# First-chunk sums before GpSimd's transfers, cached memory in 24 pieces, one K/V unit one round later

**Trace summary.** How to read it: one execution, slowest core, us unless ns; L and a number is a source line. 1 busy time by engine, 2 the same in 40 slices (tenths; PEclk the granted TensorE clock), 3 DMA queues, 4 the chain that set the end, 5 groups by cost and what they waited for, 6 DMA issues and landing times.

```text
span 673.9 us, 12330 instructions; the slowest of 8 cores (663.9 to 673.9 us)
## 1 busy us (share of the span) xinstructions
PE 651.0 (97%) x5038; PEld 598.6 (89%) x5038; DVE 338.7 (50%) x985; ACT 120.0 (18%) x363; POOL 106.5 (16%) x129
## 2 busy tenths in 40 slices
PE   7799999999999999997999999999999999999997
PEld 7577868777888899987999999999999899999996
DVE  3689977465799702512433333453345143444444
ACT  1412000433310023120211111110011221111112
POOL 1758423104780001001000000000000010000000
PEclk8799999999999999997999999999999999999999
DMA  8971279996447798839888888878897378889882
GB/s 233 305 225 48 83 232 251 148 283 214 135 115 216 252 308 242 272 99 291 263 289 284 283 284 283 281 248 287 281 286 239 104 253 284 291 287 303 282 304 87
DMA packets 49719, 159.28 MB, mean 236 GB/s; under 512 B 6656, under 2 KB 13328, under 8 KB 48528
## 3 DMA queue, kind: packets, MB, share of 16 engines
q1 hardware_dynamic: 40512, 136.26, 63.4%
q0 software_dynamic: 3280, 15.29, 9.1%
q10 hardware_dynamic: 5872, 6.96, 3.6%
HBM read 150.06 MB, written 9.35 MB: 237 GB/s over the span
## 4 chain that ended last, share of the span: by engine, by line
PE 88%; DMA 5%; DVE 2%; ACT 1%; POOL 1%; issue 1%; SPq 0%; ACTq 0%; POOLq 0%; DVEq 0%
PE PS L851 45%; PE PS L859 16%; PE PS L957 8%; PE PS L913 7%; DMA W<-in_w 3%; PE PS L874 2%; DMA WU<-in_w 2%; PE PS L1190 1%; PE PS L898 1%; PE PS L1152 1%; DVE X L693 1%; DVE XG L699 1%; PE PS L1049 1%; PE PS L1016 1%; PE PS L1129 1%
## 5 line engine op out<-in xcount | busy, mean ns | idle before, releaser
L851 PE MATMUL PS<-XG,W 128*128 128x136 f32 (+3 forms) x2048 | 248.0, 278 | 2.4 <-DVE XG L699 2.3
L851 PEld LDWEIGHTS PS<-XG,W 128*128 128x128 f32 x2048 | 241.2, 189 | 4.2 <-DVE XG L699 3.4
L859 PE MATMUL PS<-HID,W 128*128 128x136 f32 (+2 forms) x768 | 95.3, 277 | 0.0
L859 PEld LDWEIGHTS PS<-HID,W 128*128 128x128 f32 x768 | 91.2, 189 | 0.0
L773 DVE TENSOR_TENSOR G<-PS,RSTD 128x106 f32<-128x106 f32 (+1 forms) x44 | 11.7, 267 | 127.9 <-PE PS L851 122.5
L957 PE MATMUL PS<-XC,WU 128*128 128x320 f32 (+2 forms) x256 | 63.1, 408 | 3.1 <-DMA XC<-in_ctx 2.1
L957 PEld LDWEIGHTS PS<-XC,WU 128*128 128x128 f32 x256 | 46.8, 205 | 18.3 <-issue 4.2
L851 PE MATMUL PS<-MR,W 128*128 128x256 f32 x256 | 57.8, 382 | 0.0
L851 PEld LDWEIGHTS PS<-MR,W 128*128 128x128 f32 x256 | 47.9, 190 | 8.2 <-issue 1.2
L913 PE MATMUL PS<-W,MR 128*128 128x256 f32 x224 | 49.6, 381 | 0.0
L913 PEld LDWEIGHTS PS<-W,MR 128*128 128x128 f32 x224 | 42.2, 190 | 8.1 <-issue 2.5
(11 more groups left out here) (299 smaller groups left out, 709.7 us busy)
## 6 DMA issues: line engine op xcount, KB each, us to landing
W<-in_w SPq DMA_DIRECT2D x244, 512.0 KB, 5.6
KVB<-in_smemkv POOLq DMA_DIRECT2D x4, 1024.0 KB, 10.3
XC<-in_ctx SPq DMA_DIRECT2D x4, 640.0 KB, 15.4
scratch_uj<-UJ ACTq DMA_DIRECT2D x4, 532.0 KB, 12.1
UG<-scratch_uj POOLq DMA_DIRECT2D x8, 266.0 KB, 14.9
out_memkv<-KVS ACTq DMA_DIRECT2D x8, 256.0 KB, 8.4
TMR<-scratch_tm POOLq DMA_DIRECT2D x1, 2048.0 KB, 9.3
WU<-in_w SPq DMA_DIRECT2D x3, 512.0 KB, 10.0
```

The costliest lines, as they stand in the source:

```text
L851: mm = pe.matmul(out, w[:, k * P:(k + 1) * P], rhs(k), start=k == 0, stop=k == KT - 1)
L859: mm = pe.matmul(acc(o, h), w[:, o * P:(o + 1) * P], x, start=first and o % 3 == 0, stop=closes is not None, skip_group_check=True)
```

**Starting point.**

| | us |
|---|---|
| median of 3 runs | 675.16 (673.65 to 675.6) |
| the profiled execution's own time | 675.92 |
| its span, slowest core (7) | 673.9 |
| spans of cores 0 to 7 | 668.6, 663.9, 664.5, 673.7, 665.5, 670.7, 667.1, 673.9 |
| PE busy | 651.0 (97%) |
| DVE / ACT / POOL busy | 338.7 / 120.0 / 106.5 |
| mean DMA rate | 236 GB/s, 159.28 MB |

**Task.**

```
x: (frames, 1024)
layer 0: h = rms_norm(x); proj = h @ w_in
         y_a = s5_mixer(proj[:, :512])                  # state space, GLU
         y_b = swa_attention(rope(q), rope(k), v)       # 8 query heads, 2 K/V heads, with sinks
         x = x + concat(y_a, y_b) @ w_out
layer 1: B, C, V = split(rms_norm(x) @ w_in_odd); x = x + (B * conv3(C * V)) @ w_out_odd
each layer, after its mixer:
         h = rms_norm(x)
         x = x + cross_attention(h, mem_k, mem_v, wq, wo)   # 4 heads, 256 memory tokens
         h = rms_norm(x); up = h @ w_up                     # 2 x 2816 columns
         x = x + (silu(conv3(up[:, :2816])) * up[:, 2816:]) @ w_down
y = rms_norm(x)
mem_k, mem_v of the prompt = mem_prompt @ xattn_wkv, for both layers (outputs too);
those of the sample come from a cache: 2 layers x 1024 x 256 each
```

**Patch.**

- The first chunk's sums on GpSimd stand before its five transfers (`CR` to `DD`), and these no longer wait for the fourth input weight.
- The first chunk of context is issued from ScalarE's queue, `GMIX` from SyncE's.
- TensorE's total of chunk 0 comes after the first unit of chunk 1 instead of the last of chunk 0, and in chunks 1 to 3 where it was.
- Round 0 has two K/V units instead of three, and round 1 one ahead of `values` and two behind it.
- The transposes of the state space's input matrices use four PSUM banks (4, 5, 2, 3) instead of two.
- The cached memory: `KVB` of layer 0 in 8 pieces of 256 KB, each issued after one of the K/V units 22 to 29; `KVA` and `KVB` of layer 1 in 16 pieces of 256 KB, each issued after one of the steps 3 to 18 of layer 0's FFN instead of around its cross-attention.

```
-        s += kv(3 if i == 0 else 2 if i < NT else 1) + ([("values", i - 1)] if i else [])
+        s += kv(1 if i in (1, NT) else 2) + ([("values", i - 1)] if i else []) + kv(2 if i == 1 else 0)
...
# TensorE
+            def chunk_total(c):
+                pe.wait_ge(xsum, KT * (c + 1))
+                if c == 1:
+                    pe.wait_ge(xrs, 1)
+                if c > 1:
+                    pe.wait_ge(kv_copy, 2 * c - 2)
+                n = PCH[c].stop - PCH[c].start
+                pe.matmul(PS[:, 7, 0:n], ONES[:], ACC[:, c % 2, 0:n], start=True, stop=True).then_inc(xtot, 1)
...
-                    if t == (3, 2, 1, 1)[c]:
-                        pe.wait_ge(xsum, KT * (c + 1))
...
+                    if (c, t) == (1, 0):
+                        chunk_total(0)
+                    if c and t == (0, 2, 1, 1)[c]:
+                        chunk_total(c)
...
-                        if n >= 2:
-                            pe.wait_ge(par_act, n)
+                        if n >= 4:
+                            pe.wait_ge(par_act, n - 2)
...
-                            mm = pe.transpose(PS[:, 4 + n % 2, t * P:(t + 1) * P], ...
+                            mm = pe.transpose(PS[:, (4, 5, 2, 3)[n % 4], t * P:(t + 1) * P], ...
# SyncE
+            sp.dma_start(GMIX[:], a["cols"][:, 0:KT]).then_inc(gain_ld, 16)
             sp.dma_start(WU[0][:, 0:4 * P], a["w"][0][:, 0:4 * P]).then_inc(wu_ld[0], 16)
-            context_at(0, 0)
             sp.dma_start(WU[0][:, 4 * P:], a["w"][0][:, 4 * P:]).then_inc(wu_ld[4], 16)
-            context_at(0, 1)
# GpSimd
-            pool.wait_ge(wu_ld[3], 16)
+            summed(0)
             for t, nm in ((CR, "c_re"), (CI, "c_im"), (BR, "b_re"), (BI, "b_im"), (DD, "d_diag")):
                 pool.dma_start(t[:], a[nm]).then_inc(bc_ld, 16)
-            summed(0)
...
             for i in range(2):
-                pool.dma_start(KB0[:, i, :], a["smemkv"][i]).then_inc(kv_ld[0][i], 16)
+                for p in range(4):
+                    pool.wait_ge(w_used, NTH[KV_UNITS[22 + 4 * i + p]] + 1)
+                    pool.dma_start(KB0[:, i, 512 * p:512 * p + 512], a["smemkv"][i][:, 512 * p:512 * p + 512]).then_inc(kv_ld[0][i], 16)
+
+            folds("x0", 0)
+            folds("f0", 0)
...
-            for i in range(2):
-                pool.dma_start(KVA[1][i][:], a["memkv"][2 + i]).then_inc(kv_ld[1][i], 16)
-
-            folds("x0", 0)
-            for i in range(2):
-                pool.wait_ge(w_used, NTH["wo", 0, 4 * i] + 1)
-                pool.dma_start(KB1[:, i, :], a["smemkv"][2 + i]).then_inc(kv_ld[1][i], 16)
-            folds("f0", 0)
+            for f in range(16):
+                i, p = f // 8, f % 4
+                cols = slice(512 * p, 512 * p + 512)
+                pool.wait_ge(w_used, NTH["up", 0, f + 3, "gate"] + 1)
+                if f // 4 % 2:
+                    pool.dma_start(KB1[:, i, cols], a["smemkv"][2 + i][:, cols]).then_inc(kv_ld[1][i], 16)
+                else:
+                    pool.dma_start(KVA[1][i][:, cols], a["memkv"][2 + i][:, cols]).then_inc(kv_ld[1][i], 16)
# ScalarE
+            for h in range(2):
+                act.dma_start(XC[:, 4 * h:4 * h + 4, PCH[0]], a["ctx"][:, 4 * h:4 * h + 4, PCH[0]]).then_inc(x_ld[h], 16)
             act.preload_act_table_set("natural_log_exp_and_others")
-            act.dma_start(GMIX[:], a["cols"][:, 0:KT]).then_inc(gain_ld, 16)
```

More of the change, by code:

```diff
@@ L704, in blend @@
                 def blend(i, nm):
-                    dv.wait_ge(kv_ld[l][i], 16 * (1 + l))
+                    dv.wait_ge(kv_ld[l][i], 64 * (1 + l))
                     if l == 0:
@@ L1012, in turned @@
                     pe.wait_ge(*aa.at(f"yb{j - 1}"))
+                else:
+                    pe.wait_ge(par_act, 9)
                 for kv, x in enumerate("ab"):
@@ L1033, in transposes @@
                         n = 4 * ri + tq
-                        if n >= 2:
-                            pe.wait_ge(par_act, n)
+                        if n >= 4:
+                            pe.wait_ge(par_act, n - 2)
                         for t in range(4):
-                            mm = pe.transpose(PS[:, 4 + n % 2, t * P:(t + 1) * P], (PR, PI)[ri][:, 4 * tq + t].rearrange("p i c -> p (i c)"), IDENT[:])
+                            mm = pe.transpose(PS[:, (4, 5, 2, 3)[n % 4], t * P:(t + 1) * P], (PR, PI)[ri][:, 4 * tq + t].rearrange("p i c -> p (i c)"), IDENT[:])
                         mm.then_inc(par_pe, 1)
@@ L1145, in scores @@
                         pe.wait_ge(kv_copy, 24)
-                        pe.wait_ge(kv_ld[l][0], 16 * (1 + l))
+                        pe.wait_ge(kv_ld[l][0], 64 * (1 + l))
                     if h >= 2:
@@ L1184, in values @@
                         pe.wait_ge(kv_copy, 32)
-                        pe.wait_ge(kv_ld[l][1], 16 * (1 + l))
+                        pe.wait_ge(kv_ld[l][1], 64 * (1 + l))
                     pe.wait_ge(*ac.at(f"pt{h}"))
@@ L1534, in transposed @@
                     act.wait_ge(par_pe, n + 1)
-                    act.activation(BT[:, 4 * (n % 4):4 * (n % 4) + 4, n // 4, :], PS[:, 4 + n % 2, :].rearrange("p (t c) -> p t c", t=4), ACT.Copy).then_inc(par_act, 1)
+                    act.activation(BT[:, 4 * (n % 4):4 * (n % 4) + 4, n // 4, :], PS[:, (4, 5, 2, 3)[n % 4], :].rearrange("p (t c) -> p t c", t=4), ACT.Copy).then_inc(par_act, 1)
             def block_inputs(t):
```

**Predicted.** TensorE bounds the kernel, so only its idle and low-clock time on the slowest core can be won. About 11 us on core 7, limited by core 2, gave a 663 to 665 us span: 666 us, range 660.5 to 672.

**Outcome.** Slower: a run takes 1.4% more time than it did.

The changed kernel took 684.43 us (median; undisturbed runs 682.34 to 684.87) against 675.38 us (undisturbed runs 673.65 to 675.6); the ratio of the undisturbed runs is 1.0136, 95% interval 1.0104 to 1.0168: 9 us slower. The profiled execution had a span of 683.0 us on core 4.

The account below looks back on a forecast made before the run.

Parts of the forecast that it names:

- The sums no longer hold TensorE up at the start, 4 us won.: Start, core 7: TensorE's 4.1 us wait for GpSimd's sums of the first chunk goes; 4 us counted of 6.8.
- Low clock is won back with the wait.: Core 7, 23 to 44 us: a granted clock of 0.87 costs about 2.7 us; part is won, some low clock stays.
- The first context's wait of 2.1 us hardly moves.: Start, core 7: TensorE's 2.1 us wait for the first context stays nearly the same, as queues are full either way.
- Without big loads beside the output projection of cross-attention, 6.3 us are won on the slowest core.: Layer 0, core 7: moving the loads wins a 3.0 us weight-block wait and 3.3 us of low clock, all 6.3 us.
- The extra 4.2 MB mostly fit into the FFN, with 1 or 2 us lost.: Layer 0's FFN: 47 GB/s join 286 at share 0.85, up to 0.99; slack mostly holds, perhaps 1 or 2 us lost.
- The case named as the strongest way to a slower kernel: FFN: added bytes starve the weight ring, costing some 15 us against 11 won, 679 us; chance of slower 0.06.
- The slowest core then ends near the core that had no such waits.: Core 2, at 664.5 us against 673.9, wins only a few us; the slowest core ends near 663 to 665 us.
- Spreading the K/V units drops the wait of 0.8 us for the attention's output, and the transposes' bank waits as much.: First round, core 7: the 0.8 us wait for the attention's output goes, and the transposes' bank wait, about as much.

**Why the prediction was wrong.**

It said 666 us (660.5 to 672) and a faster kernel; the change made it 1.4% slower. Two steps failed: 4 us were to be won at the start, and 4.2 were lost on the mean of the eight cores (the mean core, below); 1 or 2 us were to be lost in layer 0's FFN, and 8.3 were. What each cause is worth shows against the kernel before, measured beside it (671.2 and 672.2 us): with TensorE's total of chunk 0 at its old place and all else changed the kernel took 672.9 us, with layer 1's loads of cached memory at their old places 678.4 us, and with both put back 671.2 us (a single run of each). So the late total is the main cause on the mean core, where putting it back brings the first scores 9.4 us earlier and moving the loads back is worth about 3.5 us in all. On the slowest core of the changed kernel's profile, core 4, the FFN weighs more: it took 13.6 us longer than before, the start 4.7.

- "The sums no longer hold TensorE up at the start, 4 us won." This is the first step that failed. The wait is gone and the sums were ready about 12 us earlier, but the total over them was put behind a unit of the next chunk, which TensorE reached later: it made the total at 25.07 us instead of 23.13 us (core 4). TensorE itself never needed that total; ScalarE's next squares and VectorE's chain of short operations did. Coming late, that chain ran beside GpSimd's sums of the last chunk and its scaling of weights, ten of its operations grew from about 0.2 us to between 0.5 and 1.9, and VectorE wrote the first slice of chunk 1 11 us later (60.4 against 49.4 on the mean core). TensorE had run ahead, found no free bank, waited 5.5 us, and then ran 32 matmuls in 11.41 us instead of 8.78, in a stretch with a granted clock of 0.89 instead of 1.00. With only GpSimd's last sums held back until that slice was written, the slice came at 51.0 us and the first scores at 118.5, where the changed kernel on the same chip had 59.3 and 124.7. With the total in its old place the first scores came at 116.5 us, 5.2 us before the old kernel's 121.7: a gain of the size that was forecast was there, and the place of one matmul turned it into a loss of 4.2.
- "Low clock is won back with the wait." On core 7, the slowest before, the granted clock of 23 to 44 us did rise, from 0.87 to 1.00, but over 44 to 75 us, behind the new wait, it fell from 1.00 to 0.89.
- "The first context's wait of 2.1 us hardly moves." It went, and a wait for the input weights took its place: 4.2 us on core 7, where it had been 1.0.
- "Without big loads beside the output projection of cross-attention, 6.3 us are won on the slowest core." Right in kind, smaller in size: that stage went from 48.0 to 43.3 us on core 7, 4.7 us, and from 45.1 to 43.3 on the mean core. The 3.3 us for the low clock were counted over all 30 us of the stretch, of which TensorE was busy for 25.8; and four cores without the wait had taken 43.3 us in the kernel before already, which was the size to expect.
- "The extra 4.2 MB mostly fit into the FFN, with 1 or 2 us lost." This is the second step that failed, by its size: the FFN lost 8.3 us on the mean core, and 3.6 to 13.6 us core by core; with those loads at their old places it took 125.3 us on the mean core, as before (125.6). The arithmetic (47 GB/s on top of 286 at a share of 0.85 gives 0.99) was right for the share and wrong in what a share of 0.99 means: at it core 4 moved 283 GB/s, no more than before, and the best core 312 GB/s instead of 282. 16 transfers at the same steps with a sixteenth of the bytes cost the FFN nothing (125.2 to 125.4 us), so it is bytes and not their number. The case named as the strongest way to a slower kernel, starved weights in the FFN, did happen, at about half its 15 us on the mean core and nearly all of it on core 4, and 6 in 100 was too small a chance for it.
- "The slowest core then ends near the core that had no such waits." It could not: the new wait at the start is on every core (5.5 us on each of the eight), and the FFN's loss falls on cores that had been fast, so the span of core 4 grew from 665.5 to 683.0 us.
- "Spreading the K/V units drops the wait of 0.8 us for the attention's output, and the transposes' bank waits as much." Both waits are gone, 0.8 and 0.6 to 0.7 us on each core, and the mean core needs 0.9 us less between first scores and output. Neither part was run alone.

What stays open: why a core's loss in the FFN differs from one execution to the next (126.2 to 130.2 us in one of the changed kernel on a second chip, 128.8 to 138.8 in one on the first), which of the start's other parts gives the 5.2 us, and what takes 2.0 us of them back before the mixer's output when the total and the loads are both put back. Nor was it run whether the same bytes in the FFN would cost less if they did not cross the chip's memory.

**What to carry to other kernels.**

When a wait of the busiest engine is removed by moving an instruction, ask who else waits for that instruction: a result that its own engine does not need can head the chains of two others, and it is worth making it the moment its input is there. Before moving work of VectorE or GpSimd in time, see whose short operations will then fall beside the other's long ones. And a DMA share of 0.85 at a stream's needed rate is not 15% of room: here 47 GB/s more were asked for and the cores got 0 to 30 of them in one execution. Price added bytes at the time that they take from the stream, less what the place they left gives back.

**What the runs showed of the hardware that was not expected.**

- VectorE's operations on 16 columns took 0.17 us alone, up to 0.96 us beside GpSimd additions of 1.07 us each and 1.77 to 1.87 us beside GpSimd multiplications of 1.90 us each. The chain of such operations up to the first slice of chunk 1 grew from 6.0 to 14.4 us on core 4, with ten of them stretched.
- With the DMA engines busy 0.98 to 1.00 of the time, cores running the same program moved between 283 GB/s (core 4) and 312 GB/s (core 2) over the same 100 us, and up to 321 GB/s in an execution on a second chip; at a share of 0.82 to 0.90 they had moved 281 to 284 GB/s in the kernel before with TensorE busy throughout, and one core did so at a share of 0.97 with the total and the loads put back. The Trainium skill, "HBM Reference", section "Specifications (TRN2)", gives an effective 358 GB/s or so per core when both of a pair stream; the measured stream stayed well under it here, and the measurement decides.
